# A two-layer streaming encoder on eight cores: by what each engine learns whether its core has work

## The diff under test

Each of the five engines takes its branch by a word of the launch's inputs. The host hands every core a 1x1 integer `works`, 1 on the even cores and 0 on the odd ones, and each engine loads it from DRAM into a register ahead of its branch, in place of reading the core's own index. Nothing inside the branches is touched. The program is still built with `num_devices=1`. The same edit is made for all five engines; one is shown for sync, one for tensor:

```diff
-def build(nc, wstream, xt, cols_in, bias_in, rows_in, mats_in, gf_in, out):
+def build(nc, works_in, wstream, xt, cols_in, bias_in, rows_in, mats_in, gf_in, out):
...
         @block.sync
         def _(sp):
-            with sp.If(sp.partition_id() % 2 == 0):
+            with sp.If(sp.value_load(works_in, min_val=0, max_val=1) == 1):
...
         @block.tensor
         def _(pe):
-            with pe.If(pe.partition_id() % 2 == 0):
+            with pe.If(pe.value_load(works_in, min_val=0, max_val=1) == 1):
...
     nc = bacc.Bacc("TRN2", target_bir_lowering=False, num_devices=1)
     aps = {k: nc.dram_tensor(k, v.shape, F32, kind="ExternalInput").ap() for k, v in in_maps[0].items()}
+    for core in range(CORES):
+        in_maps[core]["works"] = np.array([[core % 2 == 0]], np.int32)
     out = nc.dram_tensor("out_t", (P, 2, 2, STRIP), F32, kind="ExternalOutput").ap()
-    build(nc, aps["w_stream"], aps["x_t"], aps["cols_in"], aps["bias_in"], aps["rows_in"], aps["mats_in"],
+    works = nc.dram_tensor("works", (1, 1), mybir.dt.int32, kind="ExternalInput").ap()
+    build(nc, works, aps["w_stream"], aps["x_t"], aps["cols_in"], aps["bias_in"], aps["rows_in"], aps["mats_in"],
           aps["gf_in"], out)
```

More of the change, by code:

```diff
@@ L299, in _ @@
         def _(pool):
-            with pool.If(pool.partition_id() % 2 == 0):
+            with pool.If(pool.value_load(works_in, min_val=0, max_val=1) == 1):
                 nc.gpsimd.memset(ones[:, :], 1.0).then_inc(ones_set, 1)
@@ L550, in _ @@
         def _(dve):
-            with dve.If(dve.partition_id() % 2 == 0):
+            with dve.If(dve.value_load(works_in, min_val=0, max_val=1) == 1):
                 steps = 0
@@ L779, in _ @@
         def _(act):
-            with act.If(act.partition_id() % 2 == 0):
+            with act.If(act.value_load(works_in, min_val=0, max_val=1) == 1):
                 def copy(dst, src, done):
```

## The computation

```python
h = concat([meta, x])                                   # 272 x 4096
# layer 0
z = rms_norm(h, norm_g[0]) @ w_in_ab                    # 4096 x 8704
q, k, v, gate_a, u_b, gate_b = split(z)
y_a = window_attention(q, k, v, rel_bias, sinks) * silu(gate_a)
y_b = multiscale_pool(u_b, w_pool, pool_scale) * silu(gate_b)
h = h + concat([y_a, y_b]) @ w_out_ab                   # 4096 x 4096
# layer 1
z = rms_norm(h, norm_g[1]) @ w_in_c                     # 4096 x 12288
val, glu_gate, gate_c = split(z)
y_c = silu(layer_norm(causal_conv31(val * sigmoid(glu_gate)))) * silu(gate_c)
h = h + y_c @ w_out_c                                   # 4096 x 4096
return rms_norm(h, final_norm_g)[:, 16:]
```

## Where the time went without the edit

| what | value |
|---|---|
| time, median of 3 (lowest to highest) | 1521.37 us (1509.31 to 1543.4) |
| the profiled execution's own time | 1525.91 us |
| its span, slowest core (core 4) | 1524.1 us |
| spans of the cores, 0 to 7 | 1508.3, 1509.8, 1517.9, 1518.5, 1524.1, 1523.0, 1519.1, 1519.5 us |
| mean granted clock, 0 to 7 | 0.941, 0.941, 0.907, 0.909, 0.909, 0.905, 0.906, 0.907 |
| core 4: TensorE busy, VectorE busy | 1318.4 us (87%), 280.3 us (18%) |
| core 4: moved by DMA | 494.18 MB, mean 324 GB/s |
| core 4: chain that ended last | DMA of the weights 51%, TensorE 46% |
| core 4: TensorE idle for a chunk at L338 | 178.6 us in 126 waits |

### Profiler output for the unedited kernel

One profiled execution on the slowest core, in us unless ns is written; L12 is line 12 of the kernel. 1 busy time (PEld: TensorE's weight loads), 2 busy tenths in 40 slices (PEclk: granted clock), 3 DMA queues, 4 the chain that ended last, 5 costly groups with the idle time before them and its releaser, 6 DMA issues.

```text
span 1524.1 us, 22815 instructions; the slowest of 8 cores (1508.3 to 1524.1 us)
## 1 busy us (share of the span) xinstructions
PE 1318.4 (87%) x10998; PEld 431.5 (28%) x10998; DVE 280.3 (18%) x269; ACT 85.8 (6%) x166; POOL 11.5 (1%) x10
## 2 busy tenths in 40 slices
PE   5899999999999998988988998698888766786775
PEld 1226824333222222222222222122222211521111
DVE  3400054431000010000000006920000097200000
ACT  1100011210000000000000000000000100100000
POOL 0000200000000000000000000000000000000000
PEclk9888889988889999999999887889999999689998
DMA  9999599987999999999999999999999999569997
GB/s 299 342 338 338 196 286 333 345 298 285 317 329 341 344 345 344 338 344 343 344 338 341 341 346 344 343 346 340 343 342 341 346 347 343 203 228 343 346 348 252
DMA packets 36092, 494.18 MB, mean 324 GB/s; under 512 B 4128, under 2 KB 4256, under 8 KB 5920
## 3 DMA queue, kind: packets, MB, share of 16 engines
q1 hardware_dynamic: 34848, 486.29, 93.2%
q10 hardware_dynamic: 1152, 6.43, 1.2%
HBM read 491.66 MB, written 1.05 MB: 323 GB/s over the span
## 4 chain that ended last, share of the span: by engine, by line
DMA 51%; PE 46%; DVE 1%; ACT 1%; SPq 1%; issue 0%; ACTq 0%
DMA raw<-w_stream 51%; PE ps L338 38%; PE ps L381 2%; PE ps L467 1%; PE ps L383 1%; PE ps L385 1%; PE ps L397 1%; PE ps L450 0%; SPq L280 0%; PE ps L412 0%; PE ps L368 0%; PE ps L422 0%; PE ps L437 0%; PE ps L438 0%; PE ps L423 0%
## 5 line engine op out<-in xcount | busy, mean ns | idle before, releaser
L338 PE MATMUL ps<-raw,own 128*32 128x512 f32 x5632 | 682.8, 637 | 96.1 <-DMA raw<-w_stream 95.9
L338 PE MATMUL ps<-raw,attn 128*32 128x512 f32 x2560 | 304.3, 625 | 69.0 <-DMA raw<-w_stream 60.1
L338 PEld LDWEIGHTS ps<-raw,own 128*32 128x32 f32 x5632 | 184.8, 115 | 565.3 <-issue 402.8
L338 PE MATMUL ps<-raw,work 128*32 128x512 f32 x1536 | 192.9, 669 | 22.6 <-DMA raw<-w_stream 22.6
L338 PEld LDWEIGHTS ps<-raw,attn 128*32 128x32 f32 x2560 | 81.6, 114 | 282.6 <-issue 175.5
L338 PEld LDWEIGHTS ps<-raw,work 128*32 128x32 f32 x1536 | 54.2, 121 | 159.1 <-issue 149.1
L729 DVE TENSOR_TENSOR work<-attn,cols 128x3968 f32<-128x3968 f32 x16 | 68.7, 4292 | 34.7 <-ACT attn L887 34.2
L720 DVE TENSOR_TENSOR work<-work 128x512 f32<-128x512 f32 x6 | 3.8, 686 | 363.2 <-ACT work L881 363.2
L732 DVE TENSOR_REDUCE attn<-work 128x128 f32<-128x3968 f32 x16 | 68.6, 4286 | 0.5
L687 DVE TENSOR_TENSOR attn<-ps,attn 128x512 f32<-128x512 f32 x3 | 1.9, 684 | 176.0 <-PE ps L450 176.0
L768 DVE TENSOR_TENSOR work<-ps,work 128x512 f32<-128x512 f32 x4 | 2.7, 691 | 166.2 <-ACT work L926 166.1
(11 more groups left out here) (116 smaller groups left out, 335.2 us busy)
## 6 DMA issues: line engine op xcount, KB each, us to landing
raw<-w_stream SPq DMA_DIRECT2D x228, 2048.0 KB, 25.0
raw<-w_stream SPq DMA_DIRECT2D x4, 1024.0 KB, 18.4
work<-x_t SPq DMA_DIRECT2D x8, 416.0 KB, 22.5
attn<-bias_in ACTq DMA_DIRECT2D x1, 2496.0 KB, 34.5
work<-rows_in ACTq DMA_DIRECT2D x1, 1536.0 KB, 15.7
cols<-cols_in ACTq DMA_DIRECT2D x1, 1076.0 KB, 21.5
work<-gf_in ACTq DMA_DIRECT2D x1, 512.0 KB, 24.3
out_t<-work SPq DMA_DIRECT2D x2, 256.0 KB, 3.1
```

What stands on the lines that cost most here:

```text
L338: mm = nc.tensor.matmul(ps[TG * s:TG * s + TG, bank + i, :], stationary(j, s, g), raw[:, c % RING, STRIP * s:STRIP * s + STRIP], start=j = ...
```

## Expected

The prediction took the weight stream at 343 GB/s, and TensorE where its clock drops, as the bound. Core 0's stages summed to 1294 us, 1299 with loads and metric; a stream somewhat below 420 GB/s gave 1308, range 1270 to 1375.

## Measured

The edit saved 10.2% of the run time.

The kernel after the change takes 1361.83 us (median of 4, 1348.91 to 1368.97) beside 1532.38 us for the kernel before on the same occasions; the ratio is 0.898, with a 95% interval of 0.884 to 0.911. Its profiled execution took 1348.91 us.

What follows compares the result with a forecast made beforehand.

Steps and rivals of the forecast that it cites:

- 420 GB/s for a worker alone: Weight stream over the whole span: rises from 343 to 420 GB/s, 2.5 us a chunk, once odd cores end.
- The forecast's rival: Weight stream: 343 GB/s is a core's own 16-queue limit, so time stays 1508 us; chance 0.07 for within 2%.
- 3 us given to it: Before the first DMA, which started at 0.74 us: the new loads were given 3 us.
- The clock held, as forecast: TensorE: clock holds at 1.00 with half the cores quiet, 192 records in 20 us against 156 at 0.81.
- the term for the long middle stage: Core 0, 345 to 900 us: 4484 records at full pace, from 555 to 470 us.
- All the other terms together: Core 0's stages outside 345 to 900 us: 98, 61, 142, 83, 158, 88, 44 and 150 us.
- the start: Core 0, 0 to 125 us: becomes 98 us, 32 chunks at 2.5 us and 18 us to start.
- two later terms: Core 0, 900 to 1000 us becomes 83 us; 1335 to 1508 us, about 50 chunks still to come, becomes 150.

## Afterwards

### Why the gain was forecast right in kind and too large

- **What makes the kernel faster is the weight stream, whose limit two neighbouring cores share.** In the kernel before, the branch on the core's index was taken on all eight cores (spans 1508.3 to 1524.1 us); with the word from the host the odd ones end at 7 us. The forecast guessed 420 GB/s for a worker alone, between the 343 it had and the 686 that a pair drew together. It holds: the stream rose from 343 to 428 GB/s, and with the workers on cores 0, 1, 4 and 5, each beside a working neighbour, it was back at 340 GB/s and the kernel at 1525.22 us (ratio 0.9955 to before), with as many cores quiet. The Trainium skill (HBM Reference, Specifications) states about 358 GB/s for each of two streaming cores and about 425 GB/s for one alone; the traces agree roughly, with 343 and 428.
- **The forecast's rival has fallen.** It was that 343 GB/s is the limit of a core's own 16 queues, so that the time stays at 1508 us; the same queues moved 428 GB/s.
- **The load of that word ahead of each engine's branch costs about 2 us of the 3 us given to it, and does nothing else.** SyncE's first DMA starts at 2.74 us in place of 0.74, and with the load kept but all eight cores at work the kernel took 1532.56 us, ratio 1.003 (0.999 to 1.008).
- **The clock held, as forecast, but not for the reason given.** No worker fell to 0.81 after the change; the clock was 1.00, but for short falls to 0.50 around waits of TensorE. The forecast had it hold because half of the cores are quiet. With TensorE busy on all eight cores and nothing streamed by the odd ones it stayed at 1.00 on worker and neighbour alike, 192 records in 20 us, and the kernel took 1325.86 us; with the workers on cores 0, 1, 4 and 5, two of a die's cores at work and both streaming, it still fell to 0.81. In these runs 0.81 came only in pairs whose two cores both streamed, and on both nearly at once; what makes it fall stays open. At the old rate the clock is worth little: with the load kept and all eight cores at work, cores 6 and 7 never fell to 0.81 and took 1511 us, the others 1518 to 1529 us. No run has 428 GB/s and 0.81 together, so what the fall would cost at the new rate is not measured. The Trainium skill (TensorE: Matmul & The Clock Gate, Seeing it yourself) puts the fall to 13/16 down to three or more cores of a die with dense matmuls; the measurements decide here, and they don't follow the count of busy cores.
- **The step that failed is the term for the long middle stage** (gate b, u, out0, value and gate, 4480 matmul records), put at 470 us by the assumption that TensorE runs at full pace throughout, with no loss in the stream. It took 521 us on core 0. All the other terms together, 824 us by the forecast, took 818 us (105, 61, 142, 73, 160, 92, 46 and 139 for 98, 61, 142, 83, 158, 88, 44 and 150); that this comes so close is in part luck, as the start was 7 us too short and two later terms 10 and 11 us too long. The forecast time of 1308 us was 54 us under the measured 1361.83 us, which lies in the range of 1270 to 1375 us near its upper end; a gain of 14% was forecast and 10.2% (8.9 to 11.6) measured. About 20 of the 54 us come from the metric: the sum was made for core 0 (1339.2 us), while the slowest core was core 2 or 4 in each of the four executions (1346.9 to 1367.0 us).
- **What stood in its place: after the early end of the neighbours the stream is disturbed.** In a stretch of 40 to 80 us on three of the four workers one of the sixteen DMA engines took mostly 1.1 to 2.3 us for packets that otherwise take 611 ns, and the stream fell to about 211 GB/s; on the fourth it fell to 316 GB/s for 100 us. With the odd cores kept alive to 1287 us by VectorE alone, which used neither DRAM nor TensorE, there was no such stretch, the middle stage took 479 us on all four workers, and the kernel 1301.37 us (1300.71 to 1301.87), 60 us less than with the change alone and within 7 us of the forecast. With the odd cores ended at 504 us by the same means the long stretches came at 880 to 1060 us, and the time was 1382.08 us. With most of the matmuls of one group of frames left out on the workers they were still there (1307.03 us where 1252 us was expected without them).
- **Still open:** what acts on that DMA engine after a core has ended, and whether an end is all that can set it off. With the odd cores kept alive to 1209 us by matmuls the profiled execution had no such stretch, but in the other three (1321.76 to 1338.53 us) six of twelve worker spans were 8 to 29 us longer than the undisturbed 1307 us, and no trace shows where. Whether it comes from the launch or from the recording of the execution was not tried, nor whether a neighbour that only waits would do as well as a busy one.

### What to carry to other kernels

Ask of each idle core whether it is really idle: look at its span and GB/s, not at the branch meant to end it. A kernel bound by its weight stream wants its workers one to a pair of neighbours, which gave 428 in place of 343 GB/s for each and 10% here. And a helper core that has nothing to do was, in this kernel, better kept busy until the workers were nearly done, on something that touches its own SBUF alone: 1301 in place of 1362 us.

### What the hardware showed that was not expected

- Workers whose neighbours ended at 7 us took 31 to 69 us longer (spans of 1329.9 to 1367.0 us where 1298.5 us is the undisturbed one), and 14 to 96 us longer when the neighbours ended at 504 us. The traces show holes of their streams, some 120 to 650 us after the end. With VectorE running next door to the last 11 us there was no loss (1300.71 to 1301.87 us); with TensorE running there it varied (1311.1 to 1338.53 us).
- One slow DMA engine of sixteen halves the rate: the share of busy DMA falls to 0.58 while most single packets take 611 ns on the rest. A low share beside waits of TensorE for DMA is its mark.
- The clock stayed at 1.00 with TensorE dense on all eight cores where only one of each pair streamed. It fell to 0.81, for some 160 us at a time, on both cores of pairs that streamed together, also with only two of the die's four cores at work (187 us of core 0's span). One such pair never fell to it in 1511 us (cores 6 and 7, with all eight at work).
- While VectorE's convolution held TensorE up ahead of the layer norm (a wait of 13.3 us on core 0), the clock fell to 0.50, and the first 64 records of the norm's sums took 13.93 us after the change where they took 7.30 us before.
